# Dense layer: gate and up products with the token rows stationary

## The diff under test

The gate and up products call `product_tokens`, which the even mixer uses already: a block of 128 tokens of the stream is stationary and 512 weight columns move, 12 matmuls a piece instead of 24. Tokens then lie on partitions. The root of the norm is one value for each partition: ScalarE takes it as the scale of Silu, VectorE as the scalar of one combined multiplication. The hidden values are turned back by 8 transposes of 128x128 on TensorE for each chunk, two pieces after the last piece of the up product, into the banks of the up product; ScalarE and VectorE split them from there. The next up product waits until that has been read. The sum of squares is taken by two matmuls with one moving column.

```diff
--- before.py
+++ after.py
@@ -988,12 +988,16 @@
     return ins
 
 
+TURN_LATER = 2
+
+
 def even_ffn(k, w, x):
 
     with ExitStack() as own:
         s = Names(**{n: k.sem("ffn_" + n) for n in (
-            "res_added", "squared", "folded", "summed", "rooted", "gate_read", "gate_kept", "gate_scaled", "multiplied", "hid_hi", "hid_ready", "down_done", "added")})
-        gate, hid = k.sb("ffn_gate", [P, MF, T], own), k.sb("ffn_hidden", [P, MF, T], own)
+            "res_added", "squared", "folded", "summed", "rooted", "gate_kept", "multiplied", "turned", "hid_hi", "hid_ready", "down_done", "added")})
+        gate, hid = k.sb("ffn_gate", [P, TH, CH], own), k.sb("ffn_hidden", [P, TH, CH], own)
+        row_rstd = k.sb("ffn_rstd", [P, TH], own)
         hid_hi, hid_lo = k.sb("ffn_hid_hi", [P, 2, MF, T], own, F32R), k.sb("ffn_hid_lo", [P, 2, MF, T], own, F32R)
         sq = k.h
         block = own.enter_context(k.nc.Block())
@@ -1022,8 +1026,10 @@
                     if c == 0:
                         pe.wait_ge(s.res_added, 4)
                         pe.wait_ge(s.rooted, 1)
+                elif f % 4 == 0 and c >= 1 and kind == "gate":
+                    pe.wait_ge(s.gate_kept, 2 * c)
                 elif f % 4 == 0 and c >= 1:
-                    pe.wait_ge(s.gate_read if kind == "gate" else s.multiplied, c)
+                    pe.wait_ge(s.hid_ready, c)
                 elif f % 4 == 0 and kind == "up":
                     pe.wait_ge(s.res_added, 2)
                 if f < 4:
@@ -1039,14 +1045,23 @@
                         if f == pieces - 1 and m in (1, 3, 5):
                             ins.then_inc(s.down_done, 1)
                 else:
-                    ins = product(pe, k.bank(0 if kind == "gate" else 2, 2), w, x, j)
+                    ins = product_tokens(pe, k.bank(0 if kind == "gate" else 2, 2), w, x, j)
                 ins.then_inc(w.used, 1)
                 if f % 4 == 3:
                     pe.sem_inc(k.chunk_used, 1)
+                for c in range(FC):
+                    if f == last_piece("up", c) + TURN_LATER:
+                        pe.wait_ge(s.multiplied, 2 * c + 2)
+                        for m in range(MF):
+                            for a in range(TH):
+                                ins = pe.transpose(k.bank(2 + m // 2)[:, (m % 2) * T + a * P:(m % 2) * T + (a + 1) * P], hid[:, a, m * P:(m + 1) * P], k.c("ident"))
+                        ins.then_inc(s.turned, 1)
                 if f == 3:
                     pe.wait_ge(s.folded, 4)
                     pe.wait_ge(s.res_added, 4)
-                    pe.matmul(k.bank(6)[:, 0:T], k.c("ones"), sq[:, 0, :], start=True, stop=True).then_inc(s.summed, 1)
+                    for a in range(TH):
+                        ins = pe.matmul(k.bank(6)[:, a:a + 1], sq[:, 0, a * P:(a + 1) * P], k.c("ones")[:, 0:1], start=True, stop=True)
+                    ins.then_inc(s.summed, 1)
             for i in range(4):
                 j = ODD_FROM + i
                 pe.wait_ge(x.ready, X0 + 4 + i + 1)
@@ -1085,18 +1100,22 @@
             for f in range(3, pieces + 2):
                 for c in range(FC):
                     if f == last_piece("gate", c) + DENSE_SPLIT + 1:
-                        act.wait_ge(s.gate_read, c + 1)
-                        act.activation(flat(gate[:, :, :]), flat(gate[:, :, :]), ACT.Silu).then_inc(s.gate_kept, 1)
-                    if f == min(last_piece("up", c) + DENSE_SPLIT + 1, pieces):
-                        act.wait_ge(s.multiplied, c + 1)
-                        act.copy(hid_hi[:, c % 2, :, :], hid[:, :, :]).then_inc(s.hid_hi, 1)
+                        act.wait_ge(w.used, F0 + last_piece("gate", c) + 1)
+                        if c >= 1:
+                            act.wait_ge(s.multiplied, 2 * c)
+                        for a in range(TH):
+                            act.activation(gate[:, a, :], k.bank(a), ACT.Silu, scale=row_rstd[:, a:a + 1]).then_inc(s.gate_kept, 1)
+                    if f == last_piece("up", c) + DENSE_SPLIT + TURN_LATER:
+                        act.wait_ge(s.turned, c + 1)
+                        act.copy(hid_hi[:, c % 2, :, :], tiles(2, 2)).then_inc(s.hid_hi, 1)
                 if f < pieces + 2:
                     w.hi(act, F0 + f)
                 if f == 4:
                     act.wait_ge(s.summed, 1)
-                    act.activation(k.rstd[:, :], k.bank(6)[:, 0:T], ACT.Ln, bias=k.p("eps"), scale=1.0 / D).then_inc(s.rooted, 1)
+                    act.activation(row_rstd[:, :], k.bank(6)[:, 0:TH], ACT.Ln, bias=k.p("eps"), scale=1.0 / D).then_inc(s.rooted, 1)
                     act.wait_ge(s.rooted, 1)
-                    act.activation(k.rstd[:, :], k.rstd[:, :], ACT.Exp, scale=-0.5).then_inc(s.rooted, 1)
+                    act.activation(row_rstd[:, :], row_rstd[:, :], ACT.Exp, scale=-0.5).then_inc(s.rooted, 1)
+                    act.wait_ge(s.rooted, 2)
                     act.preload_act_table_set(SILU)
                 if f == last_piece("gate", FC - 1) + DENSE_SPLIT + 2:
                     act.preload_act_table_set(LN_EXP)
@@ -1129,8 +1148,6 @@
 
         @block.vector
         def _(dve):
-            rstd4 = bc(k.rstd[:, :], 1, MF)
-
             def add(i):
                 r = k.res[:, 2 * i:2 * i + 2, :]
                 dve.tensor_tensor(r, r, tiles(OUT_BANKS[i], 1), ALU.add).then_inc(s.res_added, 1)
@@ -1170,25 +1187,18 @@
             fold(0, 1, 1)
             for f in range(4, pieces + 2):
                 for c in range(FC):
-                    if f == last_piece("gate", c) + DENSE_SPLIT:
-                        dve.wait_ge(w.used, F0 + last_piece("gate", c) + 1)
+                    if f == last_piece("up", c) + DENSE_SPLIT:
+                        dve.wait_ge(w.used, F0 + last_piece("up", c) + 1)
+                        dve.wait_ge(s.gate_kept, 2 * c + 2)
+                        dve.wait_ge(s.rooted, 2)
                         if c >= 1:
-                            dve.wait_ge(s.multiplied, c)
-                        dve.wait_ge(s.rooted, 2)
-                        dve.tensor_tensor(gate[:, :, :], tiles(0, 2), rstd4, ALU.mult).then_inc(s.gate_read, 1)
-                    if f == last_piece("gate", c) + DENSE_SPLIT + 2:
-                        dve.wait_ge(s.gate_kept, c + 1)
-                        dve.tensor_tensor(gate[:, :, :], gate[:, :, :], rstd4, ALU.mult).then_inc(s.gate_scaled, 1)
-                    if f == last_piece("up", c) + DENSE_SPLIT:
-
-                        dve.wait_ge(w.used, F0 + last_piece("up", c) + 1)
-                        dve.wait_ge(s.gate_scaled, c + 1)
-                        if c >= 1:
-                            dve.wait_ge(s.hid_ready, c)
-                        dve.tensor_tensor(flat(hid[:, :, :]), flat(gate[:, :, :]), k.bank(2, 2), ALU.mult).then_inc(s.multiplied, 1)
-                    if f == min(last_piece("up", c) + DENSE_SPLIT + 1, pieces):
+                            dve.wait_ge(s.turned, c)
+                        for a in range(TH):
+                            dve.scalar_tensor_tensor(out=hid[:, a, :], in0=k.bank(2 + a), scalar=row_rstd[:, a:a + 1], in1=gate[:, a, :],
+                                                     op0=ALU.mult, op1=ALU.mult).then_inc(s.multiplied, 1)
+                    if f == last_piece("up", c) + DENSE_SPLIT + TURN_LATER:
                         dve.wait_ge(s.hid_hi, c + 1)
-                        dve.tensor_tensor(hid_lo[:, c % 2, :, :], hid[:, :, :], hid_hi[:, c % 2, :, :].bitcast(F32), ALU.subtract).then_inc(s.hid_ready, 1)
+                        dve.tensor_tensor(hid_lo[:, c % 2, :, :], tiles(2, 2), hid_hi[:, c % 2, :, :].bitcast(F32), ALU.subtract).then_inc(s.hid_ready, 1)
                 if f < pieces + 2:
                     w.lo(dve, F0 + f)
```

## What the kernel has to compute

```python
def rms_norm(x, g):
    xf = x.astype(jnp.float32)
    y = xf * lax.rsqrt(jnp.mean(xf * xf, axis=-1, keepdims=True) + EPS)
    return (y * g).astype(x.dtype)

def swiglu(h, w_gate, w_up, w_down):
    return (jax.nn.silu(h @ w_gate) * (h @ w_up)) @ w_down

h = h + swiglu(rms_norm(h, e_norm2_g[j]), e_ffn_w_gate[j], e_ffn_w_up[j], e_ffn_w_down[j])
```

## Baseline

| | |
|---|---|
| median of 3 runs | 1628.38 us |
| the profiled execution's own time | 1627.71 us |
| its span in the profile | 1625.7 us |
| TensorE matmul busy (share) | 1565.5 us (96%) |
| TensorE weight load busy | 1370.2 us (84%) |
| VectorE busy | 1288.5 us (79%) |
| ScalarE busy | 1064.1 us (65%) |
| granted TensorE clock, mean | 0.991 |

### One profiled run, no edit

One profiled execution on the slowest core, in us unless ns is written; L12 is line 12 of the kernel. 1 busy time (PEld: TensorE's weight loads), 2 busy tenths in 40 slices (PEclk: granted clock), 3 DMA queues, 4 the chain that ended last, 5 costly groups with the idle time before them and its releaser, 6 DMA issues.

```text
span 1625.7 us, 25927 instructions
## 1 busy us (share of the span) xinstructions
PE 1565.5 (96%) x10470; PEld 1370.2 (84%) x10470; DVE 1288.5 (79%) x1405; ACT 1064.1 (65%) x1230; POOL 23.6 (1%) x32
## 2 busy tenths in 40 slices
PE   5989999999899998999999999999999999999997
PEld 4869999999799897888888888888888888888886
DVE  5975655555776465999998999998999998999996
ACT  3635544444743235787788787788787788787785
POOL 0000000000003000000000000000000000000000
PEclk9999999999999998999999999999999999999999
DMA  6423554544532108999999999999999999999970
GB/s 212 156 105 113 199 196 169 206 174 164 200 105 94 65 2 321 396 395 393 393 391 343 357 369 370 361 370 340 358 367 371 360 366 346 358 369 372 363 286 28
DMA packets 193079, 443.07 MB, mean 273 GB/s; under 512 B 10416, under 2 KB 11712, under 8 KB 192960
## 3 DMA queue, kind: packets, MB, share of 16 engines
q1 hardware_dynamic: 192960, 441.40, 74.9%
HBM read 440.32 MB, written 1.05 MB: 271 GB/s over the span
## 4 chain that ended last, share of the span: by engine, by line
PE 61%; ACT 0%; DVE 0%; issue 0%; DVEq 0%
PE ps L2234 19%; PE ps L2236 19%; PE ps L2235 19%; PE ps L2450 2%; PE ps L2404 1%; PE ps L2498 1%; PE ps L2148 0%; PE ps L2127 0%; PE ps L2132 0%; PE ps L2413 0%; PE ps L2538 0%; ACT moe_tok_hi L2262 0%; PE ps L2460 0%; DVE res L2527 0%; DVE moe_rows_lo L2176 0%
## 5 line engine op out<-in xcount | busy, mean ns | idle before, releaser
L2228 DVE TENSOR_TENSOR moe_w_lo<-ring_more,moe_w_hi 128x1024 fp32r<-128x1024 f32 x336 | 402.0, 1223 | 42.9 <-ACT moe_w_hi L2222 39.3
L2222 ACT CAST moe_w_hi<-ring_more 128x1024 fp32r<-128x1024 f32 x336 | 348.6, 1051 | 68.1 <-PE ps L2236 67.1
L2228 DVE TENSOR_TENSOR moe_w_lo<-ring,moe_w_hi 128x1024 fp32r<-128x1024 f32 x288 | 346.9, 1223 | 40.2 <-ACT moe_w_hi L2222 36.2
L2234 PE MATMUL ps<-moe_w_hi,moe_tok_hi 128*128 128x512 f32 x896 | 354.4, 396 | 0.7 <-ACT moe_tok_lo L2262 0.7
L2236 PE MATMUL ps<-moe_w_lo,moe_tok_hi 128*128 128x512 f32 x896 | 349.5, 390 | 0.0
L2235 PE MATMUL ps<-moe_w_hi,moe_tok_lo 128*128 128x512 f32 x896 | 348.7, 389 | 0.0
L2222 ACT CAST moe_w_hi<-ring 128x1024 fp32r<-128x1024 f32 x288 | 299.8, 1051 | 66.1 <-PE ps L2236 63.4
L371 DVE TENSOR_TENSOR d_w_lo<-ring,d_w_hi 128x1024 fp32r<-128x1024 f32 (+1 forms) x160 | 192.6, 1211 | 117.4 <-ACT d_w_hi L366 116.9
L366 ACT CAST d_w_hi<-ring 128x1024 fp32r<-128x1024 f32 (+1 forms) x160 | 165.0, 1036 | 181.4 <-PE ps L424 178.1
L422 PE MATMUL ps<-d_h_hi,d_w_hi 128*128 128x256 f32 x912 | 264.0, 289 | 15.3 <-DVE d_w_lo L371 10.3
L423 PE MATMUL ps<-d_h_lo,d_w_hi 128*128 128x256 f32 x912 | 259.9, 285 | 0.0
(11 more groups left out here) (382 smaller groups left out, 1705.6 us busy)
## 6 DMA issues: line engine op xcount, KB each, us to landing
ring<-in_o_moe_w_gate_dram SPq DMA_DIRECT2D x64, 1024.0 KB, 7.0
ring_more<-in_o_moe_w_down_dram SPq DMA_DIRECT2D x64, 1024.0 KB, 6.6
ring_more<-in_o_moe_w_up_dram SPq DMA_DIRECT2D x56, 1024.0 KB, 6.9
ring<-in_o_moe_w_up_dram SPq DMA_DIRECT2D x48, 1024.0 KB, 7.1
ring_more<-in_o_moe_w_gate_dram SPq DMA_DIRECT2D x48, 1024.0 KB, 7.1
ring<-in_o_moe_w_down_dram SPq DMA_DIRECT2D x32, 1024.0 KB, 5.9
res<-in_o_moe_w_down_dram SPq DMA_DIRECT2D x16, 1024.0 KB, 6.7
ring<-in_e_w_in_dram SPq DMA_DIRECT2D x7, 2048.0 KB, 8.5
```

The lines of the kernel that those rows point to most:

```text
L2222: act.copy(x.w_hi[:, j % X_SPLIT, :], expert_slot(k, j // 2)[:, j % 2 * PIECE:(j % 2 + 1) * PIECE]).then_inc(x.hi_ready, 1)
L2228: dve.tensor_tensor(x.w_lo[:, j % X_SPLIT, :], expert_slot(k, j // 2)[:, j % 2 * PIECE:(j % 2 + 1) * PIECE], x.w_hi[:, j % X_SPLIT, :].bit ...
L2234: pe.matmul(out, x_hi, hi, start=start, stop=False)
```

## A guess before measuring

The prediction took TensorE as the limit in the dense layer. Gate and up pace -8.7, transposes +6.2 and the layer's start -0.3 summed to -2.8 us, about 1625.6 us, range 1621.8 to 1629.0 us.

## Timing with the edit

Run time stayed within half a per cent, up by 0.2%.

The changed kernel took 1633.97 us (median of 20 runs, 1629.49 to 1637.44), the kernel before 1630.4 us (20 runs, 1626.97 to 1634.76). The ratio is 1.002, 95% interval 1.0011 to 1.0029: slower by 0.2%, some 3 us. The forecast was 1625.6 us, 2.8 us under the 1628.38 us of the kernel before that it started from.

The account below looks back on a forecast made before the run.

Parts of the forecast that it names:

- Later stages are untouched: Stages behind the dense layer: the prediction took them as unchanged and gave them no term in its sum.
- Pace of the gate and up matmuls: Dense layer, TensorE: pieces of twelve 512-column matmuls take 2.72 us instead of 2.875 us; 56 pieces save 8.7 us.
- Price of the transposes: Dense layer, TensorE: eight added transposes in each of seven chunks, 0.11 us each; fifty-six cost 6.2 us.
- the two spare pieces: Dense layer, behind each chunk's transposes: two more pieces on TensorE cover the cast and the subtraction.
- Start of the layer: Dense layer's start: logarithm and exponential over 2 columns instead of 256 shorten the 1.8 us stall by 0.3 us.
- The strongest way to the slower side: Dense layer: transposes drain TensorE's stream or wait, 0.9 us a chunk, 6.3 us, ending at 1632 us; slower: chance 0.11.

## Looking back

### Why the prediction was wrong

The forecast was 1625.6 us, a gain of 2.8 us from a sum over TensorE in the dense layer, with everything outside it at nothing. The kernel became 0.2% slower, ratio 1.002 (1.0011 to 1.0029).

- *The main cause of the measured outcome is outside the changed function.* In the profiled execution TensorE waited 2.40 us instead of 1.38 us for a small weight load in the mixer of layer 1 (the odd mixer), some 20 us behind the dense layer; behind that wait its granted clock stood at 0.50 for some 10 us. Ahead of the wait the changed kernel was 0.3 us in front, some 15 us later it was 5.3 us behind. With only the order of the loads changed (the small ones issued ahead of 960 KB of constants), so that nothing waits there, the changed kernel took 1627.06 us and the kernel before 1627.16 us: the 3.6 us between their medians were this wait and the clock behind it. To judge by the times, the kernel before loses its clock there as well, in a quarter of its executions, and the changed one in nine of ten. The profile shows the clock for one execution of each; that the other executions are split by it is inferred from the times, and from the slower group going away with the wait.
- *"Later stages are untouched", a term at nothing, was the step that failed.* The stages' code is, their timing is not. The changed program is 5 blocks of 16 KB shorter, and the transfer of one block fell at 424.4 us instead of 427.8 us, on the issue of the small loads, one of which was held 2.15 us instead of 0.58 us. In the changed kernel and in three variants of it (hidden tiles at the old place, loads first, both) one of these issues took 1.07 to 2.15 us, began while a block moved or 0.05 us before it did, and ended 0.34 to 0.43 us behind the block's end. In the kernel before and in three variants of it (hidden tiles moved by 32 bytes, loads first, transposes added) no block moved during these issues and none took more than 0.59 us. That the block's transfer holds the issue is argued from this coincidence: other issues that began while a block moved took 0.37 us, and no kernel moved the block alone. What held the issue does not matter for the price of the wait, which the new order of the loads shows by itself. The Trainium skill, page "Runtime: NRT & Kernel Launch", section "Instruction fetch mechanics", says that engines refill their instruction memory in 16 KiB blocks by DMA and calls the cost mostly hidden; the trace agrees on the size (1.31 MB in 80 transfers), and whether the cost was hidden here depends on that argued link.
- *Pace of the gate and up matmuls: right.* Forecast 2.72 us a piece instead of 2.875 us, 8.7 us for 56 pieces. Twelve 512-column matmuls 0.2273 us apart instead of 24 matmuls 0.1199 us apart save 0.150 us a piece, 8.4 us.
- *Price of the transposes: right.* Forecast 0.11 us each and 6.2 us in all; measured 0.87 us for eight, 6.1 us in all, in the changed kernel and again when they were added to the kernel before alone. TensorE never waited for VectorE ahead of them, and the two spare pieces covered the cast and the split behind them.
- *Down products: missing from the sum.* They were taken as unchanged, and went from 0.1133 us to 0.1183 us a matmul, 3.2 us in all, more than the whole gain that was forecast. Two things do this, each shown by itself in the kernel before: 32 bytes of shift of the hidden tiles (a chunk 0.47 us longer), and other work on TensorE just ahead of them (0.1178 us behind transposes). They do not add up: together they give 0.1183 us. In the changed kernel it is 512-column matmuls that run just ahead, and that these do the same was not run by itself.
- *Start of the layer: right in direction, too small.* Logarithm and exponential over 2 columns instead of 256 were to shorten the first stall by 0.3 us; it went from 1.77 to 1.38 us. But the kernel before also lost its clock behind that stall (0.50 from 186 to 188 us), and the changed kernel did not, which is worth 1.7 us more. The forecast had no such term.
- *The dense layer in sum:* -8.4 + 6.1 + 3.2 - 0.4 - 1.7 = -1.2 us by these terms; measured -0.7 us (229.73 us against 230.40 us from VectorE's 41st to its 122nd split of a weight piece, a stretch that leaves the first pieces, each 0.150 us shorter, partly out; the rest of the 0.5 us between the two is not accounted for). The forecast of this part alone was -2.8 us, so it would not have come true without the wait either: with the loads first the two kernels are 0.1 us apart.
- *The strongest way to the slower side* was named as transposes that drain TensorE's stream or wait, for 0.9 us a chunk beyond their own time. They did neither: what they cost the matmul behind them was 0.08 us.

### What to carry to other kernels

Where TensorE stalls for some 1.4 to 2.4 us, as it did in these kernels, price the stall with the clock behind it: here 1.0 us more of wait brought 4.5 us more of slow matmuls. Before a change that makes a program shorter or longer is judged by its time, look for such stalls in the stages that it does not touch, and take them away in both kernels; here the order of four loads was worth 0.2% to the kernel before, more than the change itself. And when a tile is added, put it behind those that TensorE streams, so that their place does not move: that was worth 3.2 us in the kernel before and 0.5 us in the changed one.

### What the runs showed of the hardware

- Stalls and the clock: idle for 1.38 us (in five profiles) and 1.8 us (in one) TensorE kept its clock; idle for 1.77 us at the start of the dense layer (in four), 2.00 us and 2.40 us ahead of the odd mixer's small product (in one each) it fell to 0.50 behind the stall. The length of the stall alone does not decide: in both kernels TensorE also stood idle for 1.94 us near 106 us and kept its clock, and 2.25 us of idling near 68 us cost the clock in these two (0.50 behind it) but not in the changed kernel with the loads first (1.00), though nothing had been changed up to there.
- A matmul of 256 moving columns has no fixed pace: 0.1133, 0.1178, 0.1183 and 0.120 us from start to start were seen at full clock, with the same instructions for the first three. For the down products the place of the moving tile (byte 95392 or 95424 of the partition) and what ran just ahead changed it, and the pace then held for a whole run of matmuls. What in the engine does it, no run here shows.
- The issue of one of the small loads from SyncE, 0.58 us where nothing held it, took up to 2.15 us in four profiles in which a 16 KB block of instruction code moved at that moment. Other issues that met such a block took 0.37 us.
